# A hybrid decoder layer on one core: five column regions for the projection output, a contiguous fourth expert slot, and down weights with two neighbouring rows in a partition

**Profiler page.** The page is one execution under the profiler, slowest core; times in us unless marked ns, Lnnn a source line. Parts: engine busy times, 40 slices in busy tenths (PEclk is TensorE's granted clock), DMA queues, the critical chain, the costliest instruction groups (busy, mean ns, idle before and its releaser), DMA issues.

```text
span 579.1 us, 7182 instructions
## 1 busy us (share of the span) xinstructions
PE 500.5 (86%) x2620; PEld 281.2 (49%) x2620; DVE 290.4 (50%) x704; ACT 149.1 (26%) x372; POOL 93.9 (16%) x144
## 2 busy tenths in 40 slices
PE   0489899979999998999965999999888989687982
PEld 0435474435656654555554555555444545344430
DVE  4597929794857556654663266232212322123285
ACT  2401324333435272112222221222111211110221
POOL 5000005220100000001133122222111221111101
PEclk9999999989999999999985999999889998798997
DMA  8997992951960005980028999999999999999683
GB/s 289 376 352 240 327 340 70 368 220 20 279 283 2 1 1 217 382 308 36 37 50 348 347 411 402 415 413 404 405 415 415 387 415 417 390 389 419 266 318 145
DMA packets 57981, 163.88 MB, mean 283 GB/s; under 512 B 10339, under 2 KB 13940, under 8 KB 51034
## 3 DMA queue, kind: packets, MB, share of 16 engines
q1 hardware_dynamic: 46632, 147.95, 67.2%
q0 software_dynamic: 6192, 12.38, 5.7%
q10 hardware_dynamic: 5122, 3.08, 1.7%
HBM read 155.48 MB, written 16.58 MB: 297 GB/s over the span
## 4 chain that ended last, share of the span: by engine, by line
PE 63%; SPq 13%; DMA 11%; DVE 6%; issue 3%; ACT 2%; ACTq 1%; POOL 0%; DVEq 0%; POOLq 0%
PE ps L1589 20%; PE ps L1848 12%; PE ps L1759 10%; DMA early<-in_w_up 6%; SPq L500 6%; PE ps L1861 5%; SPq L504 3%; DMA wide<-in_w_up 2%; SPq L506 2%; DMA xres<-in_x 2%; PE ps L1837 2%; PE ps L1632 1%; PE ps L1785 1%; ACTq L786 1%; PE ps L1693 1%
## 5 line engine op out<-in xcount | busy, mean ns | idle before, releaser
L1589 PE MATMUL ps<-ring,hreg 128*128 128x512 f32 (+1 forms) x320 | 132.2, 568 | 2.1 <-DVE hreg L1067 2.1
L1589 PEld LDWEIGHTS ps<-ring,hreg 128*128 128x128 f32 x320 | 61.1, 195 | 63.9 <-issue 58.7
L1457 DVE TENSOR_TENSOR turned<-turned,ps 64x256 f32<-64x256 f32 x33 | 14.0, 423 | 134.8 <-ACT turned L964 134.7
L1848 PE MATMUL ps<-ring,proj 128*64 128x256 f32 x288 | 70.1, 399 | 7.7 <-DMA ring<-in_w_up 7.1
L1849 PE MATMUL ps<-ring,proj 128*64 128x256 f32 x288 | 70.1, 399 | 0.0
L1848 PEld LDWEIGHTS ps<-ring,proj 128*64 128x64 f32 x288 | 40.1, 144 | 30.6 <-DMA ring<-in_w_up 7.3
L1038 DVE SCALAR_TENSOR_TENSOR wide<-wide,csil 128x512 f32<-128x512 f32 x72 | 49.3, 747 | 2.5 <-DMA wide<-in_ada_w 2.4
L964 ACT ACTIVATE turned<-ps 64x256 f32<-64x256 f32 x33 | 12.4, 377 | 142.9 <-PE ps L1849 142.9
L715 POOL DMA_INDIRECT y_rows<-proj,hreg x31 | 30.9, 997 | 108.7 <-DVE proj L1463 108.7
L645 POOL TENSOR_TENSOR rstd<-ssq,halfm 128x1 f32<-128x1 f32 (+1 forms) x13 | 10.0, 767 | 195.2 <-DVE ssq L1340 104.9
L1849 PEld LDWEIGHTS ps<-ring,proj 128*64 128x64 f32 x288 | 40.1, 144 | 0.0
(11 more groups left out here) (332 smaller groups left out, 799.4 us busy)
## 6 DMA issues: line engine op xcount, KB each, us to landing
wide<-in_ada_w SPq DMA_DIRECT2D x24, 1024.0 KB, 8.8
ring<-in_w_gate SPq DMA_DIRECT2D x17, 1024.0 KB, 19.6
ring<-in_w_up SPq DMA_DIRECT2D x17, 1024.0 KB, 23.8
ring<-in_w_down SPq DMA_DIRECT2D x17, 1024.0 KB, 23.7
wide<-in_w_down SPq DMA_DIRECT2D x10, 1024.0 KB, 15.3
ring<-in_w_in SPq DMA_DIRECT2D x4, 2048.0 KB, 9.9
proj<-in_w_gate SPq DMA_DIRECT2D x5, 1024.0 KB, 21.5
proj<-in_w_up SPq DMA_DIRECT2D x5, 1024.0 KB, 26.1
```

The source lines that it names most:

```text
L1589: mm = pe.matmul(ps[bank_of(st)][:, 0:CW[ch]], hT[:, k, b * P:(b + 1) * P], win_sb[ch][:, k, :], start=k == 0, stop=k == KD - 1)
L1848: pe.matmul(ps[bank][0:TILE, 0:F], hx[k], w_cols(w, 0, k), start=k == 0, stop=k == KD - 1)
```

**Old kernel.**

| What | Value |
|---|---|
| Time, median of 3 runs | 581.13 us |
| Time of the profiled execution | 580.96 us |
| Its span in the profile | 579.1 us |
| TensorE matmul busy (PE) | 500.5 us, 86% |
| TensorE weight load busy (PEld) | 281.2 us, 49% |
| VectorE busy (DVE) | 290.4 us, 50% |
| ScalarE busy (ACT) | 149.1 us, 26% |
| GpSimd busy (POOL) | 93.9 us, 16% |
| DMA packets, bytes, mean rate | 57981, 163.88 MB, 283 GB/s |
| Packets under 2 KB, under 8 KB | 13940, 51034 |
| Mean granted TensorE clock | 0.955 of full |

**Computes.**

```python
proj = h @ w_in[l]                                  # 512 x 2320
g_q, g_k, g_v, g_g, g_a, s_q, s_k, s_v = jnp.split(proj, split_pts, axis=-1)
...
s_q, s_k = partial_rope(s_q, cos, sin), partial_rope(s_k, cos, sin)   # 8 and 2 heads
...
for gi in range(4):                                 # 4 groups of 8 experts
    a = jnp.einsum('td,edf->tef', h, w_gate[gi])    # d = 1024, f = 256
    u = jnp.einsum('td,edf->tef', h, w_up[gi])
    act = jax.nn.silu(a) * u * combine[:, gi, :, None]
    out = out + jnp.einsum('tef,efd->td', act, w_down[gi])
```

**Modification.** Three things are done. The projection's output gets five regions of columns in one tensor, each of them 128 partitions x 4 blocks x its own columns, ordered so that CQ to CV, CG to CA and CSK to WIN lie next to each other, the last followed by `gla_g` and 512 spare columns. Slot 3 is then three contiguous stretches of 2048 elements a partition, as the other slots are, and its down weights come in one transfer. For this the copy of the second projection chunk is split at CSK into two ScalarE activations a block, and the rotary step into one pass for 8 query heads and one for 2 key heads. The down weights of every slot are laid so that partition p holds rows 2p and 2p+1 of the 256, next to each other in memory, where it held rows p and p+128; the product on VectorE writes its 256 columns reordered to match, reading both inputs with a stride of two elements.

```diff
-        proj = sb("proj", [P, NB, WIN])
+        hall = sb("hall", [P, NB * WIN + GH * DV + D // 2])
+        at_p = {}
+        off = 0
+        for lo, hi in ((CQ, CV), (CG, CA), (CSK, WIN), (CV, CG), (CA, CSK)):
+            at_p[lo] = (off, hi)
+            off += NB * (hi - lo) + (GH * DV + D // 2 if lo == CSK else 0)
+
+        def pj(lo, hi):
+            first = max(a for a in at_p if a <= lo)
+            start, end = at_p[first]
+            assert hi <= end
+            return hall[:, start:start + NB * (end - first)].rearrange("p (b n) -> p b n", b=NB)[:, :, lo - first:hi - first]
...
-        gt_f = sb("gt_f", [P, D])
-        gla_g = sb("gla_g", [P, GH * DV])
+        gt_fh = sb("gt_fh", [P, D // 2])[:, :]
+        g0 = at_p[CSK][0] + NB * (WIN - CSK)
+        gla_g = hall[:, g0:g0 + GH * DV]
...
-        down_v = w_down.rearrange("l g e (k p) d -> (l g e) p k d", p=P)
+        down_v = w_down.rearrange("l g e (p k) d -> (l g e) p (k d)", k=FC)
...
-        heads = [proj[:, :, CQ:CV], proj[:, :, CG:CA]]
-        tails = [proj[:, :, CSK:WIN], gla_g[:, :], gt_f[:, D // 2:D]]
-        part += [heads]
+        part += [[hall[:, a * PART:(a + 1) * PART] for a in range(3)]]
...
             def gates(e, u):
                 for a, src in enumerate((gate_v, up_v)):
-                    w = src[e].rearrange("p (b n) -> p b n", b=NB) if u == MIXED else src[e]
-                    sp.dma_start(part[u][a], w).then_inc(w_sem[u], 16)
+                    sp.dma_start(part[u][a], src[e]).then_inc(w_sem[u], 16)
 
             def downs(e, u):
-                if u == MIXED:
-                    sp.dma_start(tails[0], down_v[e][:, 0, :].rearrange("p (b n) -> p b n", b=NB)).then_inc(wd_sem[u], 16)
-                    for i in range(2):
-                        sp.dma_start(tails[1 + i], down_v[e][:, 1, i * PC:(i + 1) * PC]).then_inc(wd_sem[u], 16)
-                else:
-                    sp.dma_start(part[u][2].rearrange("p (k d) -> p k d", k=FC), down_v[e]).then_inc(wd_sem[u], 16)
+                sp.dma_start(part[u][2], down_v[e]).then_inc(wd_sem[u], 16)
...
-                        act.activation(proj[:, st[2], lo:hi], ps[bank_of(st)][:, 0:hi - lo], ACT.Copy)\
-                            .then_inc(turn_free, 1)
+                        if st[1] == 1:
+                            act.activation(pj(lo, CSK)[:, st[2], :], ps[bank_of(st)][:, 0:CSK - lo], ACT.Copy)
+                            lo = CSK
+                        act.activation(pj(lo, hi)[:, st[2], :], ps[bank_of(st)][:, CW[st[1]] - (hi - lo):CW[st[1]]],
+                                       ACT.Copy).then_inc(turn_free, 1)
...
-                    qk = proj[:, :, CSQ:CSV].rearrange("p b (h d) -> p b h d", h=10)
-                    x1, x2 = qk[:, :, :, 0:HALF], qk[:, :, :, HALF:ROPE]
-                    t = [ropet[:, f] for f in range(4)]
-                    dve.tensor_tensor(t[0], x1, trig_b(1), ALU.mult)
...
+                    for lo, hi, h0 in ((CSQ, CSK, 0), (CSK, CSV, SH)):
+                        heads = (hi - lo) // HD
+                        qk = pj(lo, hi).rearrange("p b (h d) -> p b h d", h=heads)
+                        x1, x2 = qk[:, :, :, 0:HALF], qk[:, :, :, HALF:ROPE]
+                        t = [ropet[:, f, :, h0:h0 + heads] for f in range(4)]
+                        dve.tensor_tensor(t[0], x1, trig_b(1, heads), ALU.mult)
...
-                dve.tensor_tensor(eact[u % 2], sg[u % 2], ps[2 + u % 2][TILE:P, 0:F], ALU.mult).then_inc(e_act, 1)
+                dve.tensor_tensor(eact[u % 2].rearrange("t (k p) -> t k p", k=FC),
+                                  sg[u % 2].rearrange("t (p k) -> t k p", k=FC),
+                                  ps[2 + u % 2][TILE:P, 0:F].rearrange("t (p k) -> t k p", k=FC), ALU.mult).then_inc(e_act, 1)
```

More of the change, by code:

```diff
@@ L168, in layer_kernel @@
         hT = hreg[:, :].rearrange("p (k t) -> p k t", k=KD)
-        proj = sb("proj", [P, NB, WIN])
-        pflat = proj[:, :, :].rearrange("p b n -> p (b n)")
-        scm = proj[:, :, 0:D]
+        hall = sb("hall", [P, NB * WIN + GH * DV + D // 2])
[9 more added lines that the diff above has]
+            return hall[:, start:start + NB * (end - first)].rearrange("p (b n) -> p b n", b=NB)[:, :, lo - first:hi - first]
+        scm = hall[:, 0:NB * D].rearrange("p (b n) -> p b n", b=NB)
         def shared(ch, start, size):
@@ L208, in layer_kernel @@
         fin_g = early[:, 0:D]
-        gt_fh = gt_f[:, 0:D // 2]
         ident = sb("ident", [P, P])
@@ L346, in w_cols @@
         def w_cols(u, a, k):
-            if u == MIXED:
-                return heads[a][:, k // 2, (k % 2) * F:(k % 2 + 1) * F]
             return part[u][a][:, k * F:(k + 1) * F]
         def wd_cols(u, f, i):
-            if u == MIXED:
-                return tails[0][:, 2 * i:2 * i + 2, :] if f == 0 else tails[1 + i]
             return part[u][2][:, f * D + i * PC:f * D + (i + 1) * PC]
         def wd_landed(u, uses):
-            return 16 * (3 if u == MIXED else 1) * uses
+            return 16 * uses
         w_sem = [w_in0, w_in1, w_in2, w_in3, w_in4, w_in5]
@@ L406, in layer_kernel @@
         hg = [spare, hreg[:, 2 * D:3 * D]]
-        heT = [[proj[:, 2 * i + k // 4, CV + (k % 4) * P:CV + (k % 4 + 1) * P] for k in range(KD)] for i in range(2)]
-        eo = [proj[:, i, CSQ:CSK] for i in range(OUTS)]
+        heT = [[pj(CV, CG)[:, 2 * i + k // 4, (k % 4) * P:(k % 4 + 1) * P] for k in range(KD)] for i in range(2)]
+        eo = [pj(CSQ, CSK)[:, i, :] for i in range(OUTS)]
         sg = [turned[TILE:P, i * F:(i + 1) * F] for i in range(2)]
@@ L418, in layer_kernel @@
         at_place = [[hg[1][:, (NB * a + b) * P:(NB * a + b + 1) * P] for b in range(NB)] for a in range(2)]
-        by_place = [proj[:, a, CQ:CV] for a in range(2)]
+        by_place = [pj(CQ, CV)[:, a, :] for a in range(2)]
         weight2 = [turned[:, (6 + b) * P:(7 + b) * P] for b in range(NB)]
@@ L444, in place_bank, with trig_b @@
             return 2 if b % 2 == 0 else 7
-        def trig_b(i):
-            return trig[:, i, :].rearrange("p (b d) -> p b d", b=NB).unsqueeze(2).broadcast_to([P, NB, 10, HALF])
+        def trig_b(i, heads):
+            return trig[:, i, :].rearrange("p (b d) -> p b d", b=NB).unsqueeze(2).broadcast_to([P, NB, heads, HALF])
         @block.sync
@@ L916, in _ @@
                     act.wait_ge(turn_free, TURN[("proj", 4, b)] + 1)
-                    act.activation(proj[:, b, CG:CA], proj[:, b, CG:CA], ACT.Silu).then_inc(gate_ready, 1)
+                    act.activation(pj(CG, CA)[:, b, :], pj(CG, CA)[:, b, :], ACT.Silu).then_inc(gate_ready, 1)
                 elif kind == "out_proj":
@@ L1132, in _ @@
                     dve.wait_ge(trig_ready, 2)
-                    qk = proj[:, :, CSQ:CSV].rearrange("p b (h d) -> p b h d", h=10)
-                    x1, x2 = qk[:, :, :, 0:HALF], qk[:, :, :, HALF:ROPE]
-                    t = [ropet[:, f] for f in range(4)]
-                    dve.tensor_tensor(t[0], x1, trig_b(1), ALU.mult)
[L1137 to L1141, removed]
+                    for lo, hi, h0 in ((CSQ, CSK, 0), (CSK, CSV, SH)):
[4 more added lines that the diff above has]
+                        dve.tensor_tensor(t[0], x1, trig_b(1, heads), ALU.mult)
+                        dve.tensor_tensor(t[1], x2, trig_b(0, heads), ALU.mult)
+                        dve.tensor_tensor(t[2], x2, trig_b(1, heads), ALU.mult)
+                        link(dve.tensor_tensor(t[3], x1, trig_b(0, heads), ALU.mult))
+                        link(dve.tensor_tensor(x1, t[0], t[1], ALU.subtract))
+                        dve.tensor_tensor(x2, t[2], t[3], ALU.add).then_inc(rope_done, 1)
                 elif kind == "log_sigmoid":
@@ L1155, in _ @@
                     else:
-                        dve.wait_ge(rope_done, 1)
+                        dve.wait_ge(rope_done, 2)
                     for h in range(SH):
@@ L1190, in _ @@
                     dve.wait_ge(values_ready, n + 1)
-                    dve.tensor_copy(proj[:, n, CSQ:CSK], ps[6][:, :]).then_inc(attn_out, 1)
+                    dve.tensor_copy(pj(CSQ, CSK)[:, n, :], ps[6][:, :]).then_inc(attn_out, 1)
                 elif kind == "gla_decay":
@@ L1203, in _ @@
                         dve.wait_ge(gla_turned, n)
-                    q3 = proj[:, n, CQ:CK].rearrange("p (h d) -> p h d", h=GH).unsqueeze(2).broadcast_to([P, GH, 2, DK])
+                    q3 = pj(CQ, CK)[:, n, :].rearrange("p (h d) -> p h d", h=GH).unsqueeze(2).broadcast_to([P, GH, 2, DK])
                     e3 = ebr[:, 0:256].rearrange("p (h d) -> p h d", h=GH).unsqueeze(2).broadcast_to([P, GH, 2, DK])
                     dve.tensor_tensor(qdup, q3, e3, ALU.mult)
-                    dve.tensor_tensor(kdec, proj[:, n, CK:CV], enb, ALU.mult)
-                    link(dve.tensor_tensor(krem, proj[:, n, CK:CV], ebr[:, 256:512], ALU.mult))
+                    dve.tensor_tensor(kdec, pj(CK, CV)[:, n, :], enb, ALU.mult)
```

(25 more changed lines are left out.)

**Forecast.** Weights' transfers were taken to bound the expert stage from 330 to 540 us. The dips gave 3.3 us, early slices perhaps 0.8, the whole stretch up to 5.0; 4.3 us was taken, for 576.8 us, range 571.5 to 581.5.

**After the run.** The edit saved 0.64% of the run time.

The kernel after takes 578.14 us (median of 6 runs, 576.13 to 578.81), the kernel before beside it 582.87 us (6 runs). The two medians are 4.7 us apart. The text goes by the ratio of the runs, which is 0.9936 with a 95% interval of 0.991 to 0.9961: 3.7 us less, between 2.3 and 5.2. The profiled execution took 578.68 us, with a span of 576.6 us.

The account below looks back on a forecast made before the run.

Parts of the forecast that it names:

- the dips: Expert stage, slot 3's down weights in 1 and 2 KB pieces: rate drops at 403, 451 and 503 us, worth 3.3 us.
- the rest of the stretch: Expert stage, 330 to 540 us: early slices of 393 to 405 GB/s may be worth another 0.8 us.
- The step that was too large: Expert stage, 330 to 540 us: mean rate could rise from 407 to 417 GB/s, 5.0 us; 4.3 us taken.
- The step that began too early: Expert stage: DMA engines busy in every slice from 330 to 540 us, so time saved in transfers comes off the end.
- The added work: Rotary step: six more short VectorE operations, under 1.5 us, mostly off the path; four extra copies on ScalarE, which has room.
- The feared way to a slower kernel: Expert tiles: strided product doubles, TensorE held about 0.2 us on each of 33, rotary work reaches path: about 584 us.

**Why the prediction was right.**

The prediction was 576.8 us against 581.1 us before, 4.3 us less, in a range of 571.5 to 581.5 us. The kernel was set beside the kernel before twice. It took 578.14 us and 3.7 us less than before in the first comparison (ratio 0.9936, interval 0.991 to 0.9961), and 579.71 us and 2.3 us less in the second (0.9961, interval 0.9941 to 0.998). Both times lie in the range. The mechanism was right for the dips; the size that was taken for the whole was somewhat too large, and two of its steps did not hold, as told below.

**Main cause.** From about 400 us on the kernel waits for the experts' weights, and the change brings the same bytes in fewer and longer packets: 57981 packets became 47325. The time from the first expert tile to the end of the last wait for weights fell from 217.6 us to 215.0 and 214.4 us in two executions. With slot 3 alone put back to packets of 1 and 2 KB, at the new contiguous places, the kernel took 582.67 us beside 579.71 us of the unchanged kernel after, 3.1 us by their ratios, which is the whole measured gain of that comparison and most of that of the first one. With all gate and up weights in packets of 2 KB it took 591.14 us, 9.4 us more than before. Both of these kernels also issue more transfers, and that was not tried apart.

**The dips of the transfer rate were read rightly in the main.** The prediction took three dips once a round of six slots (334 to 390 GB/s against 415) as the short pieces of the down weights of the fourth slot (slot 3), worth 3.3 us. They vanished with the change and came back, with 3.1 us, when slot 3 alone was loaded in short packets. Two things were left out. More than half of the packets saved in a use of slot 3, 768 of 1408, are those of its gate and up weights, in pieces of 2 KB. And about 0.8 us of the last dip is DMA engines without work (a busy share down to 0.87 at 504 to 506 us), and not longer packets. Three uses of 1408 packets at 10 ns over 16 engines are 2.6 us, an estimate that comes near the 3.3 us together with these 0.8 us. A packet takes about 10 ns beside its bytes: 48.3 ns for 1 KB, 86.2 for 2 KB, 162.4 for 4 KB, 315.2 for 8 KB on one DMA engine. The Trainium skill, page "DMA: Bandwidth & Descriptors", section "Measured (HBM→SBUF, 128 partitions, SWDGE, issued from GpSimd)", puts the floor of a small transfer at about 10.5 ns a packet; for large packets on the sync engine's queue this trace has nearly the same remainder. The same page's section "Specifications" names 512 B as the least transfer for the full rate; here the measurement differs, since at the measured times of a packet 16 engines move 339 GB/s in packets of 1 KB, 380 in 2 KB and 416 in 8 KB.

**The new down layout was worth little, and its share is not settled.** The prediction allowed it and the rest of the stretch 1.0 us beyond the dips. With that layout alone the kernel took 0.9987 of before (0.9959 to 1.0014). With it alone undone it took 0.9967, against 0.9936 and 0.9961 of the full change. These comparisons point to between 0.3 and 1.8 us, none shows it beyond its interval. By the packets' times 24 loads x 128 packets x 10 ns / 16 would be 1.9 us, and 1.0 us for the 12 of them that land between 400 us and the last wait.

**The step that was too large: a mean rate was turned into time at the end.** The prediction raised the whole stretch from 407 to 417 GB/s, for 5.0 us, and took 4.3 us. The rate did rise, from 406.2 to 417.6 GB/s between 330 and 510 us, which by the same sum is 180 x (1 - 406.2 / 417.6) = 4.9 us. But the last wait for weights ended only 2.8 us earlier (530.5 to 527.7 us). A load of 1 MB lands in 16 parts, one for each DMA engine, and the kernel needs the last. In the kernel after the parts of a late load lie 16.7 us apart, before 6.0 us: much of the higher mean rate is the lead of the faster engines. Towards the end they run dry, and the rate falls to 346 and 291 GB/s. With the loads held back so that at most about two experts' weights were in flight the rate was 410.5 GB/s and the spread 5.3 us, and the time the same within 0.2% (579.06 us, 0.9948 of before). The Trainium skill, same page, section "Why a DMA increments its semaphore by 16 and not by 1", says that the engines finish independently and that only the full 16 means landed; the landing records agree on the first point, with parts up to 16.7 us apart.

**The step that began too early: transfers bound the stage from 330 us on.** The prediction read busy DMA engines from 330 to 540 us as a stage bound by transfers. But TensorE is busy 30.00 us of 30 from 330 to 360 and again from 360 to 390 us, in both kernels, and the queue of the weights, which waits for a slot to become free, waited 39.9 us for TensorE between 330 and 400 us, where it had waited 22.8. The time saved there was spent on that wait. All loads from 330 us on save 8704 packets (four uses of slot 3 with 1408 less each, 24 other down loads with 128 less each), at 10 ns over 16 engines 5.4 us; the loads that land between 400 us and the last wait save 5760 (three uses and 12 other loads), an estimate of 3.6 us, where 2.6 to 3.3 us were measured over the stage. Why the last engine gained no more than this, though the engines without work in the last dip are gone as well, was not tried and stays open.

**The added work is off the path, as predicted.** The rotary step in two passes lasts 7.6 us instead of 6.9; the 0.7 us more are within the 1.5 us that were allowed, and VectorE still idles 3.06 us before the attention scores, where it idled 3.81.

**The feared way to a slower kernel did not come.** The prediction's strongest case against itself was that reading with a stride of two doubles the product on VectorE. It takes 423 ns in both kernels.

**What to carry to other kernels.**

Where a stage waits for transfers, count packets, not only bytes: multiply the packets saved by the remainder that the trace shows for one (about 10 ns here) and divide by 16. Count only the loads behind the point where compute first waits for one, since busy DMA engines alone don't show that (here the first 70 us of the stretch gave nothing that is seen). And give every load the longest contiguous run at both ends, which may mean choosing which rows share a partition or regrouping dead columns into regions. Judge such a change by the landing of the last part and by the wait that it ends, not by the mean rate, since a deep queue lets fast engines run ahead, here without a gain that was seen. An expert's hidden columns may be permuted for free if the operation that writes them can read with a stride at no cost, as the product here did with a stride of two.

**What the runs showed of the hardware.**

- A packet between device memory and the on-chip memory took 48.3, 86.2, 162.4 and 315.2 ns for 1, 2, 4 and 8 KB; even from 4 to 8 KB the pace of 16 engines rises, from 404 to 416 GB/s.
- The 16 DMA engines drift apart under one steady queue of equal loads: the parts of a down load landed 2.5 us apart at 324.6 us and 16.7 us apart at 530.1 us. Two parts were last, 0.8 us apart, and the other 14 lay 2.7 to 16.7 us ahead. In the kernel before the spread shrank at slot 3's loads, from 9.5 us just before them (a down load at 508.0 us) to 5.6 us behind them (at 524.9 us).
- VectorE multiplied 64x256 float32 elements, one input from PSUM, in 423 ns with a stride of one and with a stride of two in both inputs.
